# A hybrid decoder step: the variance's sum in front of the final states' products

## The diff under test

The wait for `ycsq_ready` and the sum over `SQ` move from behind the products of the final states to in front of them, on TensorE alone. No other engine's program is touched.

```diff
                 if chain:
+                    pe.wait_ge(ycsq_ready, j + 1)
+                    head_sums(bank[7], SQ).then_inc(var_mm, 1)
                     pe.wait_ge(sax_ready, j + 1)
                     pe.wait_ge(vx_ready, j + 1)
                     for lo, hi, dst in ((1, 9, bank[1][:, 0:NSEQ * C]), (0, 1, bank[3][:, 4 * C:5 * C])):
@@ -839,8 +841,6 @@
                         heads(lambda r: dst[r], lambda r: TK[m][0][r, CHUNKS - 1, :], lambda r: SAX[r, lo:hi, :], stop=False)
                         mm = heads(lambda r: dst[r], lambda r: TK[m][1][r, CHUNKS - 1, :], lambda r: VX[r, lo:hi, :], start=False)
                     mm.then_inc(fin_mm, 1)
-                    pe.wait_ge(ycsq_ready, j + 1)
-                    head_sums(bank[7], SQ).then_inc(var_mm, 1)
                 if operands:
```

## What the kernel has to compute

```python
def rwkv_mixer(h, shift_prev, S0, v_first, p, j):
    ...
    S, y = wkv7_scan(S0.astype(f32), rh, heads(decay), kh, vh, -kk, kk * ah)
    mean = jnp.mean(y, axis=-1, keepdims=True)
    var = jnp.mean(jnp.square(y - mean), axis=-1, keepdims=True)
    yn = ((y - mean) * lax.rsqrt(var + GN_EPS)).reshape(B, T, D)
    ...
    return out, h[:, -1], S, v_first
```

## Where the time went without the edit

| what | before |
|---|---|
| median of 3 runs | 2758.86 us (2758.65 to 2759.9) |
| the profiled execution's own time | 2760.89 us |
| its span in the profile | 2759.1 us |
| TensorE matmuls busy | 2625.5 us, 95% |
| VectorE busy | 1628.5 us, 59% |
| ScalarE busy | 1302.3 us, 47% |
| GpSimd busy | 494.0 us, 18% |
| first and last square `ysq` of the state chain start at | 1406.7 us, 1787.5 us |
| mean granted TensorE clock | 0.975 of full speed |

### Its profile

The page is one execution under the profiler, slowest core; times in us unless marked ns, Lnnn a source line. Parts: engine busy times, 40 slices in busy tenths (PEclk is TensorE's granted clock), DMA queues, the critical chain, the costliest instruction groups (busy, mean ns, idle before and its releaser), DMA issues.

```text
span 2759.1 us, 68014 instructions
## 1 busy us (share of the span) xinstructions
PE 2625.5 (95%) x25416; PEld 2534.1 (92%) x25416; DVE 1628.5 (59%) x2737; ACT 1302.3 (47%) x1995; POOL 494.0 (18%) x806
## 2 busy tenths in 40 slices
PE   3899999999999969999899999889999999999997
PEld 2799999999999969999788888789999999999997
DVE  7766546665466487633456656345666466654664
ACT  1566534443344345433456566534765344433442
POOL 3222101220022310000012122222221012200222
PEclk7999999999999989999999999899999999999998
DMA  3544444444444434444200110054445444444443
GB/s 115 172 155 160 164 153 159 152 159 160 158 155 138 170 145 151 156 158 163 78 31 31 35 38 27 23 193 161 159 167 166 167 162 158 167 167 161 167 142 140
DMA packets 113711, 378.13 MB, mean 137 GB/s; under 512 B 12080, under 2 KB 22960, under 8 KB 113328
## 3 DMA queue, kind: packets, MB, share of 16 engines
q1 hardware_dynamic: 113584, 376.26, 39.8%
HBM read 363.61 MB, written 12.60 MB: 136 GB/s over the span
## 4 chain that ended last, share of the span: by engine, by line
PE 91%; DVE 5%; ACT 1%; issue 1%; POOL 0%; DVEq 0%; DMA 0%; POOLq 0%; ACTq 0%
PE bank L552 26%; PE bank L554 26%; PE bank L553 26%; PE bank L661 11%; DVE pext L1397 1%; PE bank L632 1%; DVE pinv L1287 0%; DVE h_lo L1198 0%; PE bank L788 0%; PE bank L797 0%; PE bank L616 0%; PE bank L849 0%; DVE wlo L1148 0%; PE bank L850 0%; DVE ar L1328 0%
## 5 line engine op out<-in xcount | busy, mean ns | idle before, releaser
L1148 DVE TENSOR_TENSOR wlo<-raw,whi 128x1024 fp32r<-128x1024 f32 (+1 forms) x672 | 800.5, 1195 | 667.1 <-ACT whi L872 646.7
L552 PE MATMUL bank<-h_hi,whi 128*128 128x290 f32 (+1 forms) x3520 | 1060.2, 301 | 41.2 <-DVE h_lo L1174 26.3
L872 ACT ACTIVATE whi<-raw 128x1024 fp32r<-128x1024 f32 (+1 forms) x672 | 689.9, 1033 | 829.4 <-PE bank L554 820.5
L554 PE MATMUL bank<-h_hi,wlo 128*128 128x290 f32 (+1 forms) x3520 | 1057.4, 300 | 0.0
L553 PE MATMUL bank<-h_lo,whi 128*128 128x290 f32 (+1 forms) x3520 | 1056.7, 300 | 0.0
L552 PEld LDWEIGHTS bank<-h_hi,whi 128*128 128x128 f32 x3520 | 668.6, 190 | 44.7 <-issue 30.8
L554 PEld LDWEIGHTS bank<-h_hi,wlo 128*128 128x128 f32 x3520 | 669.2, 190 | 0.0
L553 PEld LDWEIGHTS bank<-h_lo,whi 128*128 128x128 f32 x3520 | 669.1, 190 | 0.1
L552 PE MATMUL bank<-act_hi,whi 128*128 128x304 f32 (+1 forms) x1376 | 410.1, 298 | 0.9 <-DVE act_lo L1257 0.9
L554 PE MATMUL bank<-act_hi,wlo 128*128 128x304 f32 (+1 forms) x1376 | 410.4, 298 | 0.0
L553 PE MATMUL bank<-act_lo,whi 128*128 128x304 f32 (+1 forms) x1376 | 409.7, 298 | 0.0
(11 more groups left out here) (210 smaller groups left out, 2969.8 us busy)
## 6 DMA issues: line engine op xcount, KB each, us to landing
raw<-W_all SPq DMA_DIRECT2D x648, 512.0 KB, 3.3
raw<-W_all SPq DMA_DIRECT2D x32, 192.0 KB, 3.2
wkv_out<-sout SPq DMA_DIRECT2D x16, 288.0 KB, 2.2
l<-L_all SPq DMA_DIRECT2D x16, 256.0 KB, 2.9
s<-wkv_st SPq DMA_DIRECT2D x16, 256.0 KB, 2.8
x<-xT SPq DMA_DIRECT2D x4, 608.0 KB, 5.6
x_spill<-x SPq DMA_DIRECT2D x1, 2432.0 KB, 7.2
x<-x_spill SPq DMA_DIRECT2D x1, 2432.0 KB, 9.7
```

The costliest lines, as they stand in the source:

```text
L552: mm_(acc, wh, xh, start=first, stop=False)
L554: return mm_(acc, wl, xh, start=False, stop=last)
L872: activation(WHI[q][:, 0:n], RAW[q][:, 0:n], ACT.Copy).then_inc(whi_ready, 1)
L1148: tt(WLO[q][:, 0:n], RAW[q][:, 0:n], WHI[q][:, 0:n].bitcast(f32), ALU.subtract).then_inc(wlo_ready, 1)
```

## On the chip

The edit hardly moved the run time (+0.43%).

| | before | after |
|---|---|---|
| median of 5 runs each, side by side | 2759.9 us (2758.65 to 2762.76) | 2772.45 us (2770.55 to 2774.4) |
| ratio, with its 95% interval | | 1.0043 [1.003, 1.0057] |
| the profiled execution's own time | 2760.89 us | 2772.45 us |
| its span in the profile | 2759.1 us | 2770.7 us |
| from the first squares of the state chain to those of the 15th stage | 362.40 us | 370.96 us |

The change made the kernel slower by 12.55 us. The two last lines of the table are read from the timelines: the starts of the squares (`ysq`) and of the first `h_hi<-r_all` behind the chain. They hold the loss of the profiled executions: 8.56 us in the first 14 joints, 3.79 us in the last two. What lies ahead of the chain was 1.11 us shorter in this execution and what lies behind it 0.36 us longer; together that is the 11.6 us between the spans.

The account below looks back on a forecast made before the run. The prediction took TensorE's program order to bound the state chain's 16 stages. Waits of 14 x 0.57 = 8.0 us, plus 1.24 us in the next to last stage, summed to 9.2 us lost: 2768 us, between 2763.5 and 2771.

Parts of the forecast that it names:

- TensorE leads here, so what delays it delays the next stage: State chain's 16 stages: TensorE's program order leads; VectorE's next inverse level had been idle 3.32 us for TensorE.
- A wait of 0.57 us in each of fourteen stages, 8.0 us: Fourteen stages with next operands: TensorE idles until the squares are ready, 0.57 us each, 14 x 0.57 = 8.0 us lost.
- The earlier logarithm stays off the path: ScalarE in the state chain: logarithm comes earlier, idle 0.39 us before it, but nothing on TensorE waits for it; no gain.
- The other way that the prediction named: Earlier logarithm frees ScalarE's work that opens the next stage: 0.39 us saved in 14 stages, 2753 us; faster 4%.
- Nothing for the last stage: Last stage: variance comes earlier, but final states' joins ahead of VectorE's normalization come later; counted as nothing.
- For the next to last stage a wait like the 1.24 us read in the last: Next to last stage, without next operands: TensorE's wait for the squares counted as 1.24 us of loss.

## Afterwards

### Why the prediction had the sign and the cause right and the size too small

The main cause: the variance's sum reads squares that ScalarE writes, and they are ready later than the products of the final states, which TensorE used to do first in the joint, the last part of a stage. With the sum in front, TensorE waits for the squares in every stage. A stage of the state chain grew from 26.13 to 26.75 us, and the fourteen joints of stages that also prepare the next operands cost 8.56 us of the 12.55. With the sum in front in these fourteen stages alone the kernel lost 8.7 us (2767.35 us against 2758.64). With the changed order kept and the squares made ready earlier the stage took 26.07 us (the whole kernel 2763.03 against 2758.64, with the last two stages still waiting), although the products of the final states still came about a sum later in it than before; so in these stages it is the wait and not the order. With the sum between the two groups of products, where TensorE doesn't wait for the squares in these stages, the last product came 0.51 us later and the stage took 26.12 us. The Trainium skill, page "PSUM — Partial Sum Buffer", section "Engine vs sequencer instructions", says that matmuls start and complete in program order; the trace agrees: `sax`, which the products read, was ready at 1512.43, and the products still stood behind a sum that could not start before 1513.1.

Point by point:

- TensorE leads here, so what delays it delays the next stage: right. VectorE's next inverse level still waited for TensorE, 2.81 us.
- A wait of 0.57 us in each of fourteen stages, 8.0 us: nearly. It was 0.62 us and 8.56 us. The 0.57 us ended where the squares end. TensorE's sum starts 0.04 us after that (1513.06 to 1513.10), which the sum of terms left out.
- The earlier logarithm stays off the path: right. In the changed kernel the logarithm no longer waits for TensorE, and the stage is still longer. The other way that the prediction named, by which this would have saved 0.39 us a stage, isn't there.
- Nothing for the last stage: right within what can be told. With the sum in front there alone the ratio was 1.0006 [0.9997, 1.0016].
- For the next to last stage a wait like the 1.24 us read in the last: this step failed. The wait was as large as said: the sum started 1.79 us behind the one before it (the mean's), where the products had started 0.54 us behind it, 1.25 us later. But the last two stages cost 3.79 us, because the granted clock fell from 1.0 to 0.5 at the beginning of that wait, ahead of the joint's products, instead of 5.2 us behind the start of the squares. From the sum to the next stage's first products it took 4.91 us. With TensorE's waits in this joint filled by products that nobody reads it took 2.51 us at the full clock, and the time from these squares to the first copy for the output projection was 28.84 instead of 31.57 us. The early fall's share is thus 1.7 to 2.8 us over the four profiles of the change (30.51 to 31.64 us). On the whole time the filling shows as 1.3 us between medians, less than the runs' spread resolves; it is shown by the profiles.

The forecast was 2768 us, and the time lay 1.45 us above the upper bound of 2771. Of the 4.45 us between forecast and time, 1.04 us are the kernel before, which took 2759.9 us beside the change and 2758.86 us in the runs that the forecast started from; 0.56 us are the fourteen stages, and 2.55 us the last two (3.79 instead of 1.24). That leaves 0.3 us, less than the spread of the runs. The sum was built from the waits alone and had no term for the clock.

The 3.79 us are the difference of one profile of each kernel. With the sum in front in the fourteen stages alone, the last two stages, in their old order, took 26.66 us where the kernel before took 27.78, so the cost of the last two is known to about 1 us.

Open: why the fall comes so early only in the whole change. With the sum in front in the last two stages alone, or in the next to last alone, the waits there are the same, and the clock fell 8 us and more behind the squares. So the wait alone doesn't bring the early fall, and it isn't shown whether the filling puts it off by ending the idle time or, as those two edits did, by changing the program in another way. Open too is why, with the early squares, eleven times lay in two groups 4 us apart; the slower group had the lower mean granted clock (0.974 against 0.976), and where in the kernel it fell is not shown.

### What to carry to other kernels

Before an operation moves ahead on the engine that leads, compare when its input is ready with when the input of what it overtakes is ready: the difference is paid in every stage, here 0.62 us with no work added. To have the result earlier, make the input earlier first; with the squares ready in time the same order cost these stages nothing (26.07 us against 26.13). Where a chain leaves TensorE short waits, look at the granted clock beside them: filling such waits in the last two stages of the kernel before took it from 2760.7 to 2755.1 us.

### What the runs showed of the hardware

A stage with a wait can lose more than the wait. In the changed kernel TensorE waited 1.31 us for `yy` and 1.06 us for the squares in the next to last stage and worked 0.72 and 0.94 of 2 us in two stretches, and its granted clock fell from 1.0 to 0.5 (from 2.4 to 1.2 GHz); the same product then took 1.92 us instead of 1.05. The fall came within 0.3 us of the start of the squares in all four profiles of this kernel. It is not the wait alone: with the sum in front in that stage only, the waits were the same, and the clock fell 8.6 us behind the squares.

The Trainium skill, page "TensorE: Matmul & The Clock Gate", section "Part 1: The HAM clock gate", says that the throttled state is the default and that activity releases it, with two levels. The traces agree on the levels: the stretches shown read 1.00 or 0.50, and the two in between (0.57 and 0.66) have the fall inside them. They agree on activity in the last stage. In the kernel before, it runs at 0.50 with TensorE busy 1.68 of 2 us in small products between waits; with its waits filled by products of ones it ran at 1.00, and the kernel took 2755.1 us instead of 2760.7.
